# Low halves of the weights on VectorE instead of GpSimd in the output projection of the first block and the input projection of the second

## The diff under test

The low halves of both streams are made by VectorE. The two GpSimd programs disappear. The first two low halves are placed among VectorE's preparation of the inputs, each later one behind VectorE's own evacuation of a tile and before the side sums of that tile; the loops over tiles become straight code on VectorE.

```diff
+    def low_on_dve(self, dve, g, slot, w):
+        dve.wait_ge(self.w_high, g + 1)
+        self.nc.vector.tensor_tensor(self.wl[:, slot, :w], self.stage[:, slot, :w],
+                                     self.wh[:, slot, :w].bitcast(F32), ALU.subtract).then_inc(self.w_low, 1)
+
...
-    def on_dve(self, dve, job):
+    def on_dve(self, dve, job, lows=False):
 
         def one(g, slot):
             if job.dve is not None:
...
                 ins = job.dve(dve, g - job.g0, g, self.banks_of(job, slot), (slot - job.g0) % 2)
                 if ins is not None:
                     ins.then_inc(self.banks_free, 1)
+            if lows and g + 2 < self.total:
+                self.low_on_dve(dve, g + 2, slot, self.width_at(g + 2))
             if job.side is not None:
                 job.side.sums(self.nc, dve, g - job.side_from, slot)
-        span_loop(dve, job.g0, job.g0 + job.n, one)
+        if lows:
+            for g in range(job.g0, job.g0 + job.n):
+                one(g, g % 2)
+        else:
+            span_loop(dve, job.g0, job.g0 + job.n, one)
...
 class Feed:
-    def on_dve(self, dve):
+    def on_dve(self, dve, weights=None):
...
         for k in range(self.kt + 1):
+            if weights and k == 3:
+                weights(0)
             if k < self.kt:
                 scaled(k)
             if k:
                 low(k - 1)
+        if weights:
+            weights(1)
...
 class Mix:
-    def on_dve(self, dve):
+    def on_dve(self, dve, weights=None):
         for k in range(len(self.src) + 1):
+            if weights and k == 4:
+                weights(0)
...
+        if weights:
+            weights(1)
...
     # first_out; in branch_flow the same program, over row.jobs, goes too
-        @block.gpsimd
-        def _(pool):
-            for g in range(2):
-                row.low(pool, g, g, KD * P)
-            for job in jobs:
-                row.on_pool(pool, job)
-
         @block.vector
         def _(dve):
             side.credits(dve)
-            mix.on_dve(dve)
+            mix.on_dve(dve, lambda g: row.low_on_dve(dve, g, g, KD * P))
             dve.wait_ge(side.vec_ok, 1)
             for j, job in enumerate(jobs):
                 dve.wait_ge(x_in[j], 16)
-                row.on_dve(dve, job)
+                row.on_dve(dve, job, True)
...
     # branch_flow
-            feed.on_dve(dve)
+            feed.on_dve(dve, lambda g: row.low_on_dve(dve, g, g, KD * P))
             dve.wait_ge(side.vec_ok, 1)
             for job in (*to_v, to_u[0]):
-                row.on_dve(dve, job)
+                row.on_dve(dve, job, True)
...
-            for job in to_qkv[3:]:
-                row.on_dve(dve, job)
+            for job in (*to_qkv[3:], to_ab, *to_gate):
+                row.on_dve(dve, job, True)
             units.scale(dve)
```

More of the change, by code:

```diff
@@ L3627, in _ @@
             row.on_act(act, to_gate[1])
[L3629 to L3634, removed]
         @block.vector
@@ L3639, in _ @@
             late_side.credits(dve)
-            feed.on_dve(dve)
+            feed.on_dve(dve, lambda g: row.low_on_dve(dve, g, g, KD * P))
             dve.wait_ge(side.vec_ok, 1)
             for job in (*to_v, to_u[0]):
-                row.on_dve(dve, job)
+                row.on_dve(dve, job, True)
             gmlp.center(dve)
-            row.on_dve(dve, to_u[1])
+            row.on_dve(dve, to_u[1], True)
             gmlp.normalise(dve)
             for job in to_qkv[:2]:
-                row.on_dve(dve, job)
+                row.on_dve(dve, job, True)
             gmlp.copy_on_dve(dve)
-            row.on_dve(dve, to_qkv[2])
+            row.on_dve(dve, to_qkv[2], True)
             gmlp.gates(dve)
-            for job in to_qkv[3:]:
-                row.on_dve(dve, job)
+            for job in (*to_qkv[3:], to_ab, *to_gate):
+                row.on_dve(dve, job, True)
             units.scale(dve)
```

## The program it belongs to

```python
def first_block(x, c, ctx, ...):
    ...
    mix_l = jnp.concatenate([pool_l, y_rl, o_hl], axis=-1) * jax.nn.silu(g_l)
    new_x = _layer_norm(ALPHA * h_x + gt_l[:, None] * (mix_l @ w_out[l])) * ln_g[l] + ln_b[l]
    ...

def ada_mod(cond, w, b):
    m = (jax.nn.silu(cond) @ w + b)[..., None, :]
    return jnp.split(m, 6, axis=-1)

def second_block(x, c, ctx, ...):
    ...
        sh1, sc1, g1, sh2, sc2, g2 = ada_mod(c, ada_w[i], ada_b[i])
        h_lat = modulate(rms_norm(lat, norm1_g[i]), sh1, sc1)
        h_ctx = modulate(rms_norm(cx, norm1_g[i]), csh1, csc1)
        y_ctx, y_lat = ab_mixer(h_ctx, h_lat, ab_w_in[j], ...)

def ab_mixer(h_ctx, h_lat, w_in, ...):
    def run(h, state0, want_out):
        a_u, a_v, qkv, gate, alpha_raw, beta_raw = jnp.split(h @ w_in, AB_SPLITS, axis=-1)
        y_b, state = gated_deltanet(qkv, gate, alpha_raw, beta_raw, ...)
        y_a = chunk_gmlp(a_u, a_v, a_ln_g, a_ln_b, a_ws, a_bs)
        return jnp.concatenate([y_a, y_b], axis=-1) @ w_out, state
```

## The kernel as it stood

| what | us |
|---|---|
| median of 3 runs (lowest, highest) | 3291.65 (3291.47, 3299.13) |
| the profiled execution's own time | 3303.59 |
| its span | 3301.8 |
| TensorE busy in the span | 2618.2 (79%) |
| VectorE busy | 1521.2 (46%) |
| ScalarE busy | 1007.5 (31%) |
| GpSimd busy | 816.2 (25%) |
| low halves of a_in on GpSimd (25) | 61.7, mean 2.467 |
| TensorE waited for low halves in a_in (4 times) | 18.9 |
| one high half on ScalarE in a_in | 1.04 |
| one tile of a_in, low half to low half, TensorE without a pause (1297.06 to 1305.40) | 8.34 |

### One profiled run, no edit

The page is one execution under the profiler, slowest core; times in us unless marked ns, Lnnn a source line. Parts: engine busy times, 40 slices in busy tenths (PEclk is TensorE's granted clock), DMA queues, the critical chain, the costliest instruction groups (busy, mean ns, idle before and its releaser), DMA issues. The chain is left out here.

```text
span 3301.8 us, 61311 instructions
## 1 busy us (share of the span) xinstructions
PE 2618.2 (79%) x25258; PEld 2147.4 (65%) x25258; DVE 1521.2 (46%) x2400; ACT 1007.5 (31%) x1524; POOL 816.2 (25%) x479
## 2 busy tenths in 40 slices
PE   2573348858758478896878789999998999889998
PEld 2463327737648357785767668888886744567886
DVE  7778734763353477535354334413422244244142
ACT  2223322232222243334223334412223422255232
POOL 3311113204013022220311132222232200234444
PEclk9795669969779699998989799999999989899999
DMA  4440024400000135320000311211121300223222
GB/s 162 157 169 2 2 84 166 161 1 3 2 2 4 65 142 196 102 90 28 3 2 4 115 45 64 71 57 62 59 70 39 99 8 0 77 76 99 87 96 87
DMA packets 61233, 227.66 MB, mean 69 GB/s; under 512 B 5728, under 2 KB 12128, under 8 KB 59104
## 3 DMA queue, kind: packets, MB, share of 16 engines
q1 hardware_dynamic: 61024, 224.61, 19.5%
HBM read 210.96 MB, written 13.63 MB: 68 GB/s over the span
## 5 line engine op out<-in xcount | busy, mean ns | idle before, releaser
L2482 POOL TENSOR_TENSOR f_wl<-f_stage,f_wh 128x1024 fp32r<-128x1024 f32 (+1 forms) x120 | 316.0, 2634 | 610.7 <-ACT f_wh L2478 610.7
L2478 ACT ACTIVATE f_wh<-f_stage 128x1024 fp32r<-128x1024 f32 (+1 forms) x120 | 137.6, 1146 | 594.5 <-PE f_ps L2571 591.5
L2571 PE MATMUL f_ps<-h_h,f_wh 128*128 128x256 f32 (+1 forms) x704 | 238.5, 341 | 14.2 <-POOL f_wl L2482 12.8
L2732 DVE SCALAR_TENSOR_TENSOR f_xr<-f_ps,cols,f_xr 128x511 f32<-128x511 f32 (+1 forms) x132 | 83.1, 658 | 337.8 <-ACT f_xr L2725 337.3
L2571 PE MATMUL f_ps<-h_h,f_wl 128*128 128x256 f32 (+1 forms) x704 | 237.8, 340 | 0.0
L2571 PE MATMUL f_ps<-h_l,f_wh 128*128 128x256 f32 (+1 forms) x704 | 237.7, 340 | 0.0
L2571 PE MATMUL f_ps<-f_f_ah,f_wl 128*128 128x512 f32 (+1 forms) x528 | 183.8, 355 | 0.0
L2571 PE MATMUL f_ps<-f_f_ah,f_wh 128*128 128x512 f32 (+1 forms) x528 | 183.6, 355 | 0.0
L2571 PE MATMUL f_ps<-f_f_al,f_wh 128*128 128x512 f32 (+1 forms) x528 | 183.5, 354 | 0.0
L2571 PE MATMUL a_in_ps<-h_h,a_in_wh 128*128 128x256 f32 (+1 forms) x400 | 138.1, 349 | 21.9 <-POOL a_in_wl L2482 18.9
L2571 PEld LDWEIGHTS f_ps<-h_h,f_wh 128*128 128x128 f32 x704 | 133.2, 190 | 32.2 <-POOL f_wl L2482 14.0
(11 more groups left out here) (670 smaller groups left out, 6809.4 us busy)
## 6 DMA issues: line engine op xcount, KB each, us to landing
f_stage<-in_ffn_up SPq DMA_DIRECT2D x88, 512.0 KB, 3.5
f_stage<-in_ffn_down SPq DMA_DIRECT2D x32, 704.0 KB, 4.0
p_hgrn_mm_side_w<-in_ada_w SPq DMA_DIRECT2D x12, 1536.0 KB, 6.4
a_in_stage<-in_ab_w SPq DMA_DIRECT2D x25, 512.0 KB, 3.5
u_mm_side_w<-in_ada_w SPq DMA_DIRECT2D x11, 1024.0 KB, 5.0
mod_w<-in_mod_w SPq DMA_DIRECT2D x8, 1024.0 KB, 14.1
a_in_side_w<-in_ada_w SPq DMA_DIRECT2D x8, 1024.0 KB, 7.1
p_hgrn_mm_stage<-in_w_in SPq DMA_DIRECT2D x12, 512.0 KB, 7.0
```

The lines of the kernel that those rows point to most:

```text
L2478: self.nc.scalar.activation(self.wh[:, slot, :w], self.stage[:, slot, :w], ACT.Copy).then_inc(self.w_high, 1)
L2482: self.nc.gpsimd.tensor_tensor(self.wl[:, slot, :w], self.stage[:, slot, :w], self.wh[:, slot, :w].bitcast(F32), ALU.subtract).then_inc(se ...
L2571: done = self.nc.tensor.matmul(out[s][:, :tn], w, x[:, k, t0:t0 + tn], start=k == 0 and n == 0, stop=k == job.kt - 1 and n == 2)
L2732: nc.vector.scalar_tensor_tensor(out, b[:, :n - 1], self.tap(part, 0, i), out, ALU.mult, ALU.add).then_inc(self.before_ok[part], 1)
```

## A guess before measuring

TensorE was taken to pace both streams, 8.34 us a tile in the second. Tile 8 about 14 us late, plus some 3 us for normalisation, less 1.7 us from the first stream, gave +15 us: 3306 us, range 3296 to 3313.

## On the chip

The kernel now needs 0.59% more time.

| | before | after |
|---|---|---|
| median, us (9 runs each) | 3291.65 (3286.46 to 3306.26) | 3313.23 (3302.44 to 3323.23) |
| ratio, 95% interval | | 1.0059 (1.0041 to 1.0077) |
| profiled execution, us | 3303.59 | 3318.81 |
| its span | 3301.8 | 3317.0 |
| VectorE busy in the span | 1521.2 | 1533.8 |

By the ratio the kernel became slower by 0.59%, which is 19.4 us of 3291.65 (13.5 to 25.3); the two medians lie 21.6 us apart. GpSimd lost 82 us of work and VectorE gained 12.6 us.

The account below looks back on a forecast made before the run.

Parts of the forecast that it names:

- The main cause: Second stream: low half g+2 before tile g's sums on VectorE delays side and weight loads; tile 8 starts about 14 us late.
- ring: Second stream: sums 4.8, loads 6.3, high half 1.0, low half 1.2 close a loop of 13.3 us a tile against 8.34.
- The price of a low half: VectorE should need about 1.2 us for a low half, as for its other 128x1024 operation; GpSimd took 2.92 us.
- The openings: At each stream's opening, cheaper low halves let TensorE begin about 1.7 us earlier.
- Tile 4: Second stream: weight tile 4 goes out 7 to 8 us later; TensorE's tile 4 starts near 1291 in place of 1285.
- The part behind tile 8: Second stream after tile 8: only the normalisation, behind late sums, was counted, at some 3 us more.
- the normalisation, now behind late sums, costs some 3 us more: Second stream: the normalisation comes behind late sums and adds some 3 us to tile 8's 14 us delay.
- The strongest way to the other side: Second stream: side and weight loads land in some 2 us, the loop stays inside TensorE's tile, only openings count: 3287 us.

## Looking back

### Why the prediction was right, and where it was too small

The forecast was 3306 us (3296 to 3313), slower by 15 us; the kernel took 3313.23 us, slower by 19.4 us by the ratio of 1.0059. The way and the mechanism were right and the sum was some 4 us small. By the ratio the time is 3311 us, inside the range; the median itself lies 0.2 us above its end.

**The main cause, right.** The prediction said that low half g+2, put ahead of the side sums of tile g on VectorE, would hold back the next side load and the weight tile queued behind it, and close a ring of 13.3 us a tile against TensorE's 8.34. That is what cost the time. The low halves of the kernel after start 13.1 to 13.3 us apart from tile 4 on, TensorE waits 14.0 us for tile 4 where it had waited 5.0, and the stretch from the stream's beginning to tile 8 is 14.6 us longer; forecast were 14. That the sizes agree so closely is in part luck: 13.0 us had come up by tile 7, and 1.6 us more came because TensorE's granted clock was 0.50 for 3.2 us after its wait at tile 7, which no term of the sum had. The runs show the ring from both sides. The kernel before with that order alone added, nothing moved, took 3325.84 us, 28.6 to 40.2 us more than before. The changed kernel with VectorE's program as it is, and the weight tiles issued ahead of the side loads and weight tile 4 ahead of the 3 MB store, took 3284.36 us, 4.9 to 12.2 us less than before. What costs most of the time is not that VectorE makes the low halves, but that a weight tile hangs on sums which hang on the weight tile before it.

**The price of a low half, right.** About 1.2 us on VectorE was forecast from another operation of that size; 1.21 to 1.23 us were measured, against 2.34 to 3.38 us on GpSimd. The Trainium skill, page "VectorE: DVE Perf Modes", section "The TRN2 errata — SBUF-src ops pay a fixed extra latency per instruction", has (N+151)/0.96 ns for a float32 tensor_tensor add. An estimate by it is 1224 ns at 1024 elements, and the trace's median of 1219 ns for this subtraction agrees.

**The openings.** Forecast were 1.7 us for each stream. In the first TensorE began 1.7 us earlier after the first gate product (5.68 us behind it, not 7.34), and 2.2 us were left at the second stream's beginning. In the second, counted from VectorE's first instruction, TensorE began its first tile only 0.4 us earlier (6.79 us, not 7.20), since the low half now stood behind VectorE's preparation of the inputs and started 0.7 us after its high half was made (1233.65 to 1234.36; on GpSimd 0.1 us after it), and its second tile 2.0 us earlier (19.81, not 21.84).

**Tile 4, 2 us early.** TensorE's tile 4 was forecast near 1291 in place of 1285 and began at 1288.56. The second stream itself began 2.3 us earlier than before, a shift that the prediction counted only at the end; within the stream tile 4 was 5.8 us late.

**The part behind tile 8, mis-sized.** The step "the normalisation, now behind late sums, costs some 3 us more" was the whole forecast for what follows tile 8; measured were 6.9 us more, and the normalisation had the smaller part. It started at 1352.07, right behind the sums, 9.2 us after tile 8 had begun; in the kernel before it started 3.9 us after that (1334.45). For that step TensorE paid 1.3 us at tile 10. Not forecast were 1.1 us more in the transposes (1.8 for 0.7) and 1.1 us more in the gating products (5.9 for 4.8), where VectorE's copies and sums stand behind a low half of 1.2 us, and 3.0 us at tile 20; one wait of 0.8 us in the kernel before went away. These make 5.7 us. After the wait at tile 20 the granted clock was 0.50 from 1472.0 to 1475.2 and 1.00 in the kernel before, which cost 1.7 us there; over the whole stretch behind tile 8 the lower clock took 0.9 us more than before, an estimate from granted clock and busy time in short slices of the two traces. For tile 20 the profile of the kernel after shows the row of events. ScalarE waits for the weights of tile 20, makes their high half, and only then empties tile 18 from its bank; VectorE takes that tile through four instructions (its taps), and the low half of tile 20 stands behind them. Timelines of ScalarE and of VectorE:

```profile
1466.19 1.06 ACT L2478 ACTIVATE a_in_wh<-a_in_stage 128x1024 fp32r<-128x1024 f32 x1 [8.77 <-DMA a_in_stage<-in_ab_w]
```

```profile
1468.22 1.14 DVE L3543 SCALAR_TENSOR_TENSOR qkv<-a_in_ps,cols,qkv 128x255 f32<-128x255 f32 x2 [8.27 <-ACT qkv L3537]
1469.40 1.14 DVE L3547 SCALAR_TENSOR_TENSOR qkv<-a_in_ps,cols,qkv 128x255 f32<-128x255 f32 x2
1470.45 1.22 DVE L2487 TENSOR_TENSOR a_in_wl<-a_in_stage,a_in_wh 128x1024 fp32r<-128x1024 f32 x1
```

GpSimd, which does nothing else here, could have begun the low half about 1467.2, when the high half was made; VectorE began at 1470.45. The weights themselves were late because they, too, stand in SyncE's queue behind a side load that waits for sums: the sums of tile 17 ended at 1459.95 and weight tile 20 was issued at 1460.41. This part the reordered loads do not mend: with the weight tiles ahead of the side loads in the first eight tiles alone 5.6 us of it stayed, with the sums ahead of the low halves 7.9 us. Here the low halves do cost by standing in VectorE's order. With the order alone added to the kernel before and the low halves still on GpSimd, the transposes and the gating products waited 0.6 and 4.7 us, as before, and no wait for low half 20 was left; that stretch was 6.3 us longer all the same, 3.5 us of it in another wait. What each single wait costs was not measured by itself.

**The strongest way to the other side**, loads that land in 2 us, did not come: ScalarE's high half of tile 3, which waited for the weights alone, began at 1263.61, 6.2 us after the side load ahead of them was issued at 1257.38; forecast were 6.3.

Not settled: the change in the first stream alone took 4.0 to 13.5 us less than before, of which the profile shows 1.9 us, and the reordered loads 4.9 to 12.2 us less, of which the changed stretches show 1.9 us. The other stretches run the same code and differ between the profiles by several us: from the second stream's end to attention's output projection it was 1343.5 us in the kernel before, 1339.6 after, and 1331.7 to 1333.8 in the profiles of the four kernels built for comparison. One profile of each can't tell whether that is chance, so the cause of these last us stays open.

### What to carry to other kernels

When an operation moves to another engine, look first at which program order it joins; here that counted for more than its own duration, which had fallen by more than half. Write down what each operation behind it releases (a buffer, and through it a load, and every load queued behind that one), and follow the ring round once: if it comes back to the operation, its length a tile must be below the pace of the bounding engine. Such a ring can be opened without touching the engine's program, as here, by issuing the load that bounds the work ahead of the load that waits; look also at what else stands ahead of it in the queue, such as the 3 MB store.

### What the runs showed of the hardware

VectorE was held while GpSimd ran. In the kernel before, a side sum that met a low half took 3.42 us. Timeline of both engines:

```profile
1254.70 2.49 POOL L2482 TENSOR_TENSOR a_in_wl<-a_in_stage,a_in_wh 128x1024 fp32r<-128x1024 f32 x1 [1.79 <-ACT a_in_wh L2478]
...
1254.86 3.42 DVE L463 SCALAR_TENSOR_TENSOR a_in_side_w<-a_in_side_w,a_in_side_vec 128x1024 f32<-128x1024 f32 x1
```

GpSimd ended at 1257.19 and the sum 1.1 us later, at 1258.28. That is nearly the 1.22 us of a sum alone, so it looks stopped and not slowed. The Trainium skill, page "SBUF — State Buffer", section "Who interferes with whom", says that an instruction of VectorE with two inputs in SBUF contends with a GpSimd instruction that reads SBUF, and calls the contention an exclusive lock; the rows agree. In the kernel after all 56 sums of the second stream took 1.22 to 1.23 us, 68.4 us together instead of 77.8. Such relief is why VectorE's busy time grew by 12.6 us only, though 33 low halves of 1.22 us came to it. It did not show in the time: VectorE idled 7.4 us of each 13.2 in the ring.

A load issued right behind the 3 MB store was late. Weight tile 4 could be used 13.5 us after its issue, with the store ahead of it in the queue, and weight tile 5 after 5.9 us. With weight tile 4 put ahead of the store, weight tile 5 stood behind it and needed 14.8 us (1268.79 to 1283.61).
